# Reordering the entry of four feed-forward blocks on ScalarE and VectorE in a two-block transformer kernel

**Trace summary.** How to read it: one execution, slowest core, us unless ns; L and a number is a source line. 1 busy time by engine, 2 the same in 40 slices (tenths; PEclk the granted TensorE clock), 3 DMA queues, 4 the chain that set the end, 5 groups by cost and what they waited for, 6 DMA issues and landing times. The chain is left out here.

```text
span 2022.9 us, 33284 instructions
## 1 busy us (share of the span) xinstructions
PE 2007.5 (99%) x12322; PEld 1766.4 (87%) x12322; DVE 1273.5 (63%) x2245; ACT 1064.1 (53%) x1764; POOL 1124.2 (56%) x936
## 2 busy tenths in 40 slices
PE   9999999999999999999999999999999999999999
PEld 7998998777778889989988998998878778998997
DVE  7752765667762477626768763665688868742762
ACT  7642654344443456525656652564677766642651
POOL 2764775433333448746764765776323345764873
PEclk9999999999999999999999999999999999999999
DMA  4232323421221323332232333223344432332322
GB/s 171 95 110 89 112 96 117 138 84 64 73 74 52 100 79 115 110 110 84 95 109 80 115 103 106 94 92 120 115 131 129 128 107 76 112 106 84 113 95 96
DMA packets 69087, 206.19 MB, mean 102 GB/s; under 512 B 8448, under 2 KB 9472, under 8 KB 68928
## 3 DMA queue, kind: packets, MB, share of 16 engines
q1 hardware_dynamic: 67520, 201.29, 30.8%
q10 hardware_dynamic: 1408, 2.78, 0.4%
HBM read 189.49 MB, written 2.10 MB: 95 GB/s over the span
## 5 line engine op out<-in xcount | busy, mean ns | idle before, releaser
L624 POOL TENSOR_TENSOR w_lo<-raw,w_hi 128x512 fp32r<-128x512 f32 (+2 forms) x464 | 520.7, 1148 | 635.0 <-ACT w_hi L1255 473.3
L1255 ACT ACTIVATE w_hi<-raw 128x512 fp32r<-128x512 f32 (+2 forms) x472 | 358.8, 765 | 320.9 <-PE ps L701 253.8
L636 POOL TENSOR_TENSOR w_lo<-s,w_hi 128x512 fp32r<-128x512 f32 x234 | 312.3, 1336 | 190.3 <-ACT w_hi L1255 189.1
L777 PE MATMUL ps<-t_hi,w_hi 128*128 128x256 f32 x1248 | 354.3, 284 | 6.8 <-DVE scratch L1954 3.8
L779 PE MATMUL ps<-t_hi,w_lo 128*128 128x256 f32 x1248 | 353.9, 284 | 0.0
L778 PE MATMUL ps<-t_lo,w_hi 128*128 128x256 f32 x1248 | 353.9, 284 | 0.0
L636 POOL TENSOR_TENSOR w_lo<-raw,w_hi 128x512 fp32r<-128x512 f32 x234 | 302.6, 1306 | 58.6 <-ACT w_hi L1255 58.6
L777 PE MATMUL ps<-xn_hi,w_hi 128*128 128x256 f32 x936 | 265.1, 283 | 2.4 <-ACT scratch L1255 2.2
L778 PE MATMUL ps<-xn_lo,w_hi 128*128 128x256 f32 x936 | 264.9, 283 | 0.0
L779 PE MATMUL ps<-xn_hi,w_lo 128*128 128x256 f32 x936 | 264.8, 283 | 0.0
L699 PE MATMUL ps<-xn_hi,w_hi 128*128 128x512 f32 x648 | 258.7, 399 | 0.0
(11 more groups left out here) (260 smaller groups left out, 3759.3 us busy)
## 6 DMA issues: line engine op xcount, KB each, us to landing
raw<-weights SPq DMA_DIRECT2D x294, 512.0 KB, 3.3
raw<-weights SPq DMA_DIRECT2D x68, 256.0 KB, 2.7
raw<-weights SPq DMA_DIRECT2D x32, 384.0 KB, 3.0
k_hi_twice<-sb_k_hi SPq DMA_DIRECT2D x31, 128.0 KB, 2.3
k_lo_twice<-sb_k_lo SPq DMA_DIRECT2D x31, 128.0 KB, 2.3
x_sb<-x_t SPq DMA_DIRECT2D x8, 256.0 KB, 5.9
bias<-rel ACTq DMA_DIRECT2D x1, 2048.0 KB, 8.7
q_both<-sb_q_hi SPq DMA_DIRECT2D x16, 128.0 KB, 2.2
```

Source lines behind the costliest of these rows:

```text
L624: last = nc.gpsimd.tensor_tensor(w_lo[s][:, k, :], raw[s][:, k, :], w_hi[s][:, k, :].bitcast(F32), ALU.subtract)
L636: nc.gpsimd.tensor_tensor(quad_of(n, i, w_lo), factor(n, F, i, raw, s_sum), quad_of(n, i, w_hi).bitcast(F32), ALU.subtract).then_inc(S["q_ ...
L777: pe.matmul(to, w[0][:, k, :], hi, start=opens, stop=False, skip_group_check=True)
L1255: return nc.scalar.activation(dst, src, ACT.Copy)
```

**Old kernel.**

| | before |
|---|---|
| time, median of 3 runs | 2024.87 us (2024.82 to 2025.09) |
| time of the profiled execution | 2024.87 us |
| its span | 2022.9 us |
| granted TensorE clock | 0.999 of full speed |
| PE (TensorE matmul) busy | 2007.5 us, 99% |
| DVE (VectorE) busy | 1273.5 us, 63% |
| ACT (ScalarE) busy | 1064.1 us, 53% |
| POOL (GpSimd) busy | 1124.2 us, 56% |
| DMA, mean rate | 102 GB/s |

**Task.**

```python
def _rmsnorm(x, g):
    xf = x.astype(jnp.float32)
    y = xf * lax.rsqrt(jnp.mean(xf * xf, axis=-1, keepdims=True) + EPS)
    return (y * g.astype(jnp.float32)).astype(x.dtype)

def _swiglu(x, w_in, w_out):
    gate, up = jnp.split(x @ w_in, 2, axis=-1)
    return (jax.nn.silu(gate) * up) @ w_out

# first block
x = x + 0.5 * _swiglu(_rmsnorm(x, n1_g[l]), ffn1_w_in[l], ffn1_w_out[l])
...
x = x + merged @ w_out[l]
x = x + 0.5 * _swiglu(_rmsnorm(x, n3_g[l]), ffn2_w_in[l], ffn2_w_out[l])
return _rmsnorm(x, nf_g)
# second block
x = x + 0.5 * swiglu(rms_norm(x, n1), wi1, wo1)
...
x = x + stick_breaking_attention(xn, *mix_params)
...
x = x + 0.5 * swiglu(rms_norm(x, n2), wi2, wo2)
```

**Modification.** It touches only the order of instructions. In `plain_tiles` of ScalarE: for block 0 the rounding of weight quarter 1 and the copies for the weight sums move behind the rounds of t and of h, and for blocks 1 to 3 the norm (`first_norm`, `second_norm`) moves ahead of the rounds of t and, as to `first_norm`, ahead of the rounding of unit `u + 1`; `copy_a` goes ahead of `round_7(n, F, 5)`. On VectorE the weight sums of block 0 move behind all splits of t, and `sums_of_first` is `sum_1`, `sum_3`, `sum_2`. In the tails, ScalarE rounds t of the same step rather than of the step before, and VectorE splits that of one step before rather than two. The mean's matmuls move from k tile 1 to k tile 2 of their unit.

```diff
--- before.py
+++ after.py
@@ -1432,32 +1432,31 @@
                 for k in range(QUAD):
                     if k == 2:
                         silu(0, 2)
-                        round_7(0, PLAIN[0], 1)
-                        copy_c(0, PLAIN[0])
                     round_t(0, k)
-                round_7(0, PLAIN[0], 5)
+                round_h(0, 2)
+                round_7(0, PLAIN[0], 1)
+                copy_c(0, PLAIN[0])
                 copy_a(0, PLAIN[0])
-                round_h(0, 2)
-                round_7(0, PLAIN[0], 6)
-                round_7(0, PLAIN[0], 2)
+                for i in (5, 6, 2):
+                    round_7(0, PLAIN[0], i)
                 silu(0, 3)
                 round_h(0, 3)
                 return
             u = FFN_BASE[n]
             round_sums(FFN_STAT[n])
             ahead(u)
+            first_norm(FFN_STAT[n])
             ahead(u + 1)
+            if n == 2:
+                second_norm()
             for j in range(T_IN_TAIL[n], QUAD):
                 round_t(n, j)
-            first_norm(FFN_STAT[n])
-            if n == 2:
-                second_norm()
             F = PLAIN[n]
             round_7(n, F, 1)
             copy_c(n, F)
             silu(n, 0)
+            copy_a(n, F)
             round_7(n, F, 5)
-            copy_a(n, F)
             round_h(n, 0)
             round_7(n, F, 6)
             round_7(n, F, 2)
@@ -1554,14 +1553,12 @@
             square(k, b, stat, k)
             round_input(k, t)
             if t in FFN_INPUT:
-
                 m = FFN_INPUT.index(t)
                 if k < QUAD:
                     make_xg(m, k)
-                if 1 <= k <= QUAD:
-                    round_t1(m, k - 1)
-                elif QUAD < k <= QUAD + T_IN_TAIL[m]:
-                    round_t(m, k - QUAD - 1)
+                    round_t1(m, k)
+                elif k < QUAD + T_IN_TAIL[m]:
+                    round_t(m, k - QUAD)
 
         def mixer_out_1():
 
@@ -1829,10 +1826,10 @@
                     make_t1(m, k)
                 elif k < QUAD + T_IN_TAIL[m]:
                     make_t(m, k - QUAD)
-                if 2 <= k <= QUAD + 1:
-                    split_t1(m, k - 2)
-                elif QUAD + 1 < k <= QUAD + 1 + T_IN_TAIL[m]:
-                    split_t(m, k - QUAD - 2)
+                if 1 <= k <= QUAD:
+                    split_t1(m, k - 1)
+                elif QUAD < k <= QUAD + T_IN_TAIL[m]:
+                    split_t(m, k - QUAD - 1)
 
         def add_square(k, squares, stat):
             dve.wait_ge(S["sq_done"], k + (DT * stat + 1))
@@ -2058,18 +2055,11 @@
                 make_t(0, 2)
                 make_t(0, 3)
                 split_both(0)
-                sum_1(0, PLAIN[0])
-                sum_3(0, PLAIN[0])
                 split_both(1)
                 plain_h(0, 2)
                 split_both(2)
                 split_both(3)
-                sum_2(0, PLAIN[0])
                 split_h(0, 2)
-                rest_of_6(0, PLAIN[0])
-                plain_gate(0, 3)
-                plain_h(0, 3)
-                split_h(0, 3)
             else:
                 split_sums(FFN_STAT[n])
                 for j in range(T_IN_TAIL[n], QUAD):
@@ -2091,6 +2081,12 @@
                 plain_gate(n, 1)
                 plain_h(n, 1)
                 split_h(n, 1)
+                return
+            sums_of_first(n, 0)
+            rest_of_6(n, PLAIN[n])
+            plain_gate(n, PLAIN[n] - 1)
+            plain_h(n, PLAIN[n] - 1)
+            split_h(n, PLAIN[n] - 1)
 
         def make_t1(m, k):
 
@@ -2597,7 +2593,7 @@
     return {S_FFN1: 6, S_FFN3: 5}.get(stat, DT - 1)
 
 
-MEAN_AT = 1
+MEAN_AT = 2
 
 
 def mean_bank(stat):
```

**Estimate beforehand.** TensorE, 99% busy, was taken as the bound, its 9.0 us of waits at feed-forward entries capping any gain. Terms 3.1 + 0.8 - 0.8 + 1.6 = 4.7 us on 2024.87 gave 2029.6, 8 in 10 between 2026.0 and 2032.5.

**Outcome.** New time over old: 1.0068, so slower.

| | before | after |
|---|---|---|
| time, median | 2024.84 us | 2039.18 us (2037.29 to 2039.55) |
| ratio to before | 1 | 1.0068, 95% interval 1.0051 to 1.0086 |
| span of the profiled execution | 2022.9 us | 2037.1 us |
| granted TensorE clock, mean | 0.999 | 0.997 |
| PE busy | 2007.5 us | 2013.0 us |

A forecast was written before the change was run, and what follows sets the result against it.

The forecast's parts named there:

- The tails, paced by TensorE, give nothing: In the tails: the reordering there was to change nothing, since TensorE sets their pace; 0 us.
- The norm ahead of unit u + 1: Second block's entry: unit u + 1 is rounded only after the norm, its rest ready about 750, TensorE waiting 1.3 us.
- second block: Its entry: rounds and rests of t come late, plain_gate slips from 746.66 to about 750.8; 3.1 us lost.
- third: Third block's entry: the earlier norm outweighs the delay and VectorE loses less to GpSimd before it; 0.8 us gained.
- fourth: Fourth block's entry: delay pushes four rounds and rests, plain_gate about 1.1 us late, 0.25 back; 0.8 us lost.
- such collisions for the second block: Second block's entry: the rests of the two big rounds of t meet GpSimd's subtractions; no separate size given.
- The first block: Sums 1 and 3 follow the splits, exposing copy, difference and rounding in a row; chain ends about 1.6 us later.
- The strongest way to the other side: If rests of t don't hold up plain_gate, all four chains start about 0.7 us sooner: about 2022.5 us; faster 0.1.

**Why the prediction was wrong.**

The prediction was slower by 4.7 us, 2029.6 (2026.0 to 2032.5). The kernel took 2039.18 us against 2024.84 before, 14.3 us slower. Unit u + 1 is here the weight unit that `ahead(u + 1)` rounds, the up half of the second plain tile; the first gate is VectorE's first `plain_gate` of a block, which needs the norm.

**The main cause is the tails, where the prediction had put zero.** In the tail that makes the next block's input, ScalarE now rounds t1 (and for the second and third block two parts of t) of the same step, which VectorE has still to make; before, it rounded that of the step before. With the tails of both engines put back, the changed kernel took 2031.17 us, so they cost 8.0 us. With only ScalarE's two lines moved, the kernel before went from 2025.0 to 2032.3 us. By the profiled executions with and without the new tails, they cost 0.9 us in the second block, 3.3 in the third and 4.3 in the fourth. In the tail of the fourth, ScalarE of the changed kernel shows:

```profile
1667.27 0.42 ACT L1255 ACTIVATE t_hi<-t_raw 128x256 fp32r<-128x256 f32 x1 [2.12 <-DVE t_raw L2094]
...
1675.49 0.42 ACT L1255 ACTIVATE t_hi<-t_raw 128x256 fp32r<-128x256 f32 x1 [2.30 <-DVE t_raw L2094]
...
1679.76 1.04 ACT L1255 ACTIVATE w_hi<-raw 128x1024 fp32r<-128x1024 f32 x1
```

and behind that unit GpSimd and TensorE:

```profile
1680.88 2.95 POOL L624 TENSOR_TENSOR w_lo<-raw,w_hi 128x512 fp32r<-128x512 f32 x2 [6.37 <-ACT w_hi L1255]
...
1683.89 0.50 PE L699 MATMUL ps<-xn_hi,w_hi 128*128 128x512 f32 x1 [2.33 <-POOL w_lo L624]
```

VectorE needs ScalarE's square of step k for its first work of the step, and makes t1 only after that and the rest of xn. ScalarE now needs t1 before it can go to the next square. So the two take turns where they had worked side by side. In the kernel before the same unit was rounded at 1668.02 us, so it comes 11.74 us later, of which 7.57 had been lost in earlier blocks. Of the 4.3 us, 2.3 are this wait and 1.7 the lower clock behind it (last section).

**"The tails, paced by TensorE, give nothing" is the step that failed.** In the kernel before, TensorE has no wait in a tail, nor at the first units of the block that it feeds. Both rest on ScalarE, which rounds those units inside the tail; now it comes late to them. A tail with a slow pace is no protection. In the tail in front of the third block the updates of x come 7 to 8 us apart, and still ScalarE of the changed kernel shows:

```profile
1076.11 0.85 ACT L1255 ACTIVATE t_hi<-t_raw 128x768 fp32r<-128x768 f32 x1 [3.84 <-DVE t_raw L2113]
1076.86 1.04 ACT L1255 ACTIVATE w_hi<-raw 128x1024 fp32r<-128x1024 f32 x1
```

where the kernel before had:

```profile
1068.66 0.83 ACT L1255 ACTIVATE t_hi<-t_raw 128x768 fp32r<-128x768 f32 x1
1069.40 1.04 ACT L1255 ACTIVATE w_hi<-raw 128x1024 fp32r<-128x1024 f32 x1
```

Beyond the 3.95 us lost until then, that unit is rounded 3.51 us later, and TensorE waits 1.45 us for its rest. In the fourth block's tail four updates run in one go (2.80 us for the four), and from there ScalarE and VectorE set the pace themselves, so that their waits for each other add up.

**The norm ahead of unit u + 1: right in mechanism, too small in size, and in the third block of the wrong sign.** The prediction had the norm wait for the mean while unit u + 1 waits behind it, TensorE waiting 1.3 us for its rest, and the rounds and rests of t late. The waits are 1.59, 0.74 and 1.59 us in the last three blocks. With that unit ahead of the norm again the changed kernel took 2033.05 us, 6.1 us less; and moving the norm alone, with the mean where it was, cost the kernel before 4.6 us. By block, all of the change but the tails (the kernel with the tails put back):

- second block: 3.1 us predicted, 3.65 measured (3.70 less 0.05);
- third: 0.8 us gained predicted, 0.37 lost; the first gate, relative to the end of the second block, was 0.48 us later, not earlier;
- fourth: 0.8 us predicted, 2.41 lost (6.48 less 4.07); the gate came 2.50 us later by the same count, not 1.1.

The fourth block's term was too small in the main because the four splits of t took 6.21 us, where they had taken 3.56:

```profile
1698.88 6.21 DVE L2119 TENSOR_TENSOR t_lo<-t_raw,t_hi 128x768 fp32r<-128x768 f32 x4 [3.22 <-ACT t_hi L1255]
```

GpSimd ran three subtractions in that stretch, two halves of unit u + 1 and one quarter:

```profile
1698.19 3.24 POOL L624 TENSOR_TENSOR w_lo<-raw,w_hi 128x512 fp32r<-128x512 f32 x2 [6.94 <-ACT w_hi L1255]
1701.65 1.76 POOL L636 TENSOR_TENSOR w_lo<-raw,w_hi 128x512 fp32r<-128x512 f32 x1 [0.21 <-ACT w_hi L1255]
```

With unit u + 1 ahead again the four took 3.56 us; with both put back, where only the quarter met them, 4.65. The prediction named such collisions for the second block and gave the fourth no time of its own for them. The Trainium skill, "SBUF — State Buffer", section "SBUF: two separate sides", describes the pair of ports that VectorE and GpSimd share as an exclusive lock, held for a whole instruction. The trace agrees: a split that started 0.07 us after a GpSimd subtraction of 1.29 us took 2.05 us, the others beside it 0.95. Over the four splits one subtraction adds 1.1 us (4.65 - 3.56) and three add 0.9 us each ((6.21 - 3.56) / 3).

**The first block: 1.6 us lost predicted, none measured.** With only its part of the change the kernel took 2024.70 us against 2024.99, a difference within the noise; in the trace that block's entry is 0.3 us shorter. The wait for the copy (1.07 us) and that for the rounding (0.66 us), for which the prediction had 1.6 us, did appear. But it set nothing against them: two instructions of VectorE that GpSimd had stretched took 0.42 us in place of 1.40 and 0.95 in place of 2.06. Where the two engines meet now, it is GpSimd's subtraction that stretches, to 2.31 us.

**The parts don't simply add.** The tails are worth 8.0 us with unit u + 1 behind the norm and 5.2 with it ahead (2033.05 less 2027.81); that unit's place is worth 6.1 us with the new tails and 3.4 with the old (2031.17 less 2027.81). With both put back 2.8 us stay. That is some 1 us for each of the last three blocks, from what is left of the change there: the norm ahead of the rounds of t, the mean 0.68 us later, `copy_a` earlier. Which of these makes it was not tried apart. Of the 2.8 us of overlap, 2.2 lie in the fourth block (6.69 - 2.41 - 3.10 + 0.98 by the lateness of the four kernels). They show between the mean and the first gate: 9.6 us with unit u + 1 behind the norm, whichever tails; 8.2 with both put back; 6.0 with that unit ahead and the new tails. In the last of these the tails hold up the mean more than VectorE's sums of t, which end 2.3 us after it, where with both put back they end 3.7 us after it and the gate stands behind them. No run tried this apart.

**The strongest way to the other side** was 2022.5 us, if the rests of t did not hold up the first gate (its own four times 0.7 us would give 2022.1). They did: in the second block the gate went from 746.66 to 751.40 us, right behind the splits; 750.8 had been predicted.

**What to carry to other kernels.**

When an engine is made to wait for something of the same step rather than of the step before, look at what else that engine does later for others, not only at whether the bottleneck waits in that loop now: here ScalarE's rounding of the next weights stood behind those waits. An instruction that has long been ready should not stand behind one that must wait for a late result: the weight unit behind the norm cost 3.4 us with the old tails and 6.1 with the new. Undo each part by itself and also together, since two parts that delay the same thing are not worth their sum.

**What the runs showed of the hardware.**

TensorE's granted clock fell at some of the waits. Two views by stretch (us, PE, PEld, DVE, ACT, POOL busy, then PEclk), first the kernel after, then the changed kernel with both parts put back:

```profile
1680.00:1685.00 5.00, 2.67 (x11) 1.80 (x10) 5.00 (x8) 4.35 (x6) 2.95 (x2) 0.94 0.06 10
1685.00:1690.00 5.00, 5.00 (x18) 4.00 (x17) 4.93 (x7) 2.83 (x4) 1.46 (x2) 0.72 0.26 95
1690.00:1695.00 5.00, 5.00 (x24) 4.14 (x23) 4.79 (x10) 0.00 (x0) 1.25 (x1) 1.00 0.31 105
```

```profile
1695.00:1700.00 5.00, 2.38 (x16) 2.15 (x15) 4.12 (x7) 4.42 (x7) 1.63 (x2) 0.89 0.00 0
1700.00:1705.00 5.00, 5.00 (x35) 4.93 (x33) 3.31 (x6) 3.57 (x7) 2.60 (x3) 0.77 0.06 13
```

In the first, TensorE had waited 2.33 us, and 18 matmuls ran in the next 5 us where 24 did in those behind them. The two stretches below full clock are worth 1.7 us (5 x 0.28 + 5 x 0.06), and that much was lost: from the matmul behind the wait to the mean it is 11.26 us, where it is 9.52 with the tails put back and no fall there. A mean of 0.72 lies between the two levels, 1.2 and 2.4 GHz: part of the stretch at each. In the second, the clock fell at the end of a wait of 2.62 us. After the waits of 1.59 us it stayed at 1.00. The length of a wait does not settle it by itself: in the third block the kernel before waited 2.01 us and the clock fell (0.71 over 5 us), the kernel with only the first block changed waited 2.00 us at the same place and it stayed at 1.00. The Trainium skill, "TensorE: Matmul & The Clock Gate", section "HAM oscillation — how this bites in real kernels", describes a matmul kernel in which TensorE waits about 3 to 5 us between groups of matmuls and starts each next group at half clock. Here shorter waits were followed by half clock too, those of 2.01, 2.33 and 2.62 us.

Whether a fall costs time depends on what comes behind. Of the two kernels just named one has the fall in the third block and the other has not, yet both stand within 0.1 us of each other at the end of that block: the matmuls are held by v1 afterwards either way. At the fourth block's first units nothing takes it up. The changed kernel has a second fall in its fourth block, behind a wait of 2.14 us for a weight quarter, and it costs nothing: from the gate to the matmul that waits for v1 it is 12.34 us, and 12.36 with the tails put back, where no fall is. Of its five executions one took 2037.29 us at a mean clock of 0.999, the others 2039.16 to 2039.55 at 0.997.
